# A mixture-of-experts layer in 24 tiles of two 64-row parts instead of 32 tiles of 128 rows

### Which function is being tuned?

```python
def hier_moe(h, w_coarse, b_coarse, w_fine, b_fine, w_gate, w_up, w_down):
    ...
    eid = grp * EXPERTS_PER_GROUP + fi
    gates = jnp.sum(jax.nn.one_hot(eid, N_EXPERTS, dtype=jnp.float32) * fw[..., None], axis=1)
    hid = jax.nn.silu(jnp.einsum('nd,edf->nef', hf, w_gate)) * jnp.einsum('nd,edf->nef', hf, w_up)
    hid = hid * gates.astype(hid.dtype)[..., None]
    return jnp.einsum('nef,efd->nd', hid, w_down).reshape(b, t, d)
```

### What was edited?

Each expert's row visits are padded to a multiple of 64, so 48 parts of 64 rows suffice. Tile j of 24 holds part j (side A, rows 0 to 63) and part j+24 (side B, rows 64 to 127). The transposes and the work on ScalarE and VectorE still take 128 rows at once; the products are done for each side by itself, on its 64 columns of the array and with its own expert's weights. Each side has two weight slots. Side A's matmuls read the slot at an address from a register; side B's read a fixed buffer, to which VectorE copies the slot's weights in every tile. Gate/up and down weights have semaphores of their own. Side B's slots lie where the rows are staged before the loop, so its first load waits until these are stored. The gather of rows has three buffers instead of four, and the loops are unrolled by six. In the sample softmax, the maximum is accumulated by the copies, and the exponential is taken in five pieces, each of which releases the transposes of its part.

```diff
-NTILE = (2 * TOK + NE * (P - 1)) // P
-W_SLOTS = 4
+HP = P // 2
+PARTS = (2 * TOK + NE * (HP - 1)) // HP
+NTILE = PARTS // 2
+UNROLL = 6
+W_SLOTS = 2
...
+    def gate_up(i, k):
+        slot = pe.value_load(m.meta[0:1, bass.ds(i * UNROLL + k, 1)], min_val=0, max_val=(W_SLOTS - 1) * W_SLOT)
+        pe.wait_ge(s["act_xe"], nth(i, k, 1) + base)
+        pe.wait_ge(s[f"ga_in{k % 2}"], nth(i, k, 2, 32) + 32 * (NTILE // 2) * l)
+        pe.wait_ge(s["dve_cg"], nth(i, k, 1) + base)
         for d in range(DT):
-            last = pe.matmul(ps[:, 2 + k % 2, :], v.xt[:, k % 2, d], v.w[:, bass.ds(slot + d * 512, 512)], start=(d == 0), stop=(d == DT - 1))
+            pe.matmul(ps[0:HP, 2 + k % 2, :], v.xt[:, k % 2, d, 0:HP], v.wa[:, bass.ds(slot + d * 512, 512)], start=(d == 0), stop=(d == DT - 1))
+            last = pe.matmul(ps[HP:P, 2 + k % 2, :], v.xt[:, k % 2, d, HP:P], v.wf[:, d * 512:d * 512 + 512], start=(d == 0), stop=(d == DT - 1))
         last.then_inc(s["pe_gu"], 1)
...
+        pe.wait_ge(s[f"da_in{k % 2}"], nth(i, k, 2, 16) + 16 * (NTILE // 2) * l)
+        pe.wait_ge(s["dve_cd"], nth(i, k, 1) + base)
         for c in range(2):
             for f in range(2):
-                last = pe.matmul(ps[:, 5 + c, :], v.hidt[:, k % 2, f], v.w[:, bass.ds(slot + (4096 + f * D + c * 512), 512)], start=(f == 0), stop=(f == 1))
+                at = 4096 + f * D + c * 512
+                pe.matmul(ps[0:HP, 5 + c, :], v.hidt[:, k % 2, f, 0:HP], v.wa[:, bass.ds(slot + at, 512)], start=(f == 0), stop=(f == 1))
+                last = pe.matmul(ps[HP:P, 5 + c, :], v.hidt[:, k % 2, f, HP:P], v.wf[:, at:at + 512], start=(f == 0), stop=(f == 1))
         last.then_inc(s["pe_dn"], 1)
...
+    def copy_gate_up(i, k):
+        slot = side_b(i, k)
+        settle()
+        dve.wait_ge(s[f"gb_in{k % 2}"], nth(i, k, 2, 32) + 32 * (NTILE // 2) * l)
+        if not first(i, k, 1):
+            dve.wait_ge(s["pe_gu"], nth(i, k - 1, 1) + base)
+        mark(dve.tensor_copy(v.wf[:, 0:4096], v.wb[:, bass.ds(slot, 4096)]), s["dve_cg"], nth(i, k, 1) + base)
+
+    def copy_down(i, k):
+        ...
+        mark(dve.tensor_copy(v.wf[:, 4096:6144], v.wb[:, bass.ds(slot + 4096, 2048)]), s["dve_cd"], nth(i, k, 1) + base)
...
+    with dve.Fori(1, NTILE // UNROLL) as i:
+        for k in range(UNROLL):
+            copy_gate_up(i, k)
+            up(i, k - 1)
+            copy_hid(i, k - 1)
+            copy_down(i, k - 1)
...
+    def weights(i, k):
+        early = isinstance(i, int) and UNROLL * i + k < W_SLOTS
+        which = [(side, w, of(i, k, 0, side, (W_SLOTS - 1) * W_SLOT), of(i, k, 1, side, NE - 1), of(i, k, 2, side, 1)) for side, w in enumerate((v.wa, v.wb))]
+        for side, w, slot, e, new in which:
+            if not early:
+                sp.wait_ge(s["dve_cg" if side else "pe_gu"], nth(i, k - W_SLOTS, 1) + base)
+            elif side and k == 0:
+                sp.wait_ge(s["hr_out"], 16 * TT * (l + 1))
+                sp.wait_ge(s["dve_steps"], step("dve_tok", l))
+            gate_up(i, k, side, w, "gb_in" if side else "ga_in", slot, e, new)
+        for side, w, slot, e, new in which:
+            if not early:
+                sp.wait_ge(s["dve_cd" if side else "pe_dn"], nth(i, k - W_SLOTS, 1) + base)
+            down(i, k, side, w, "db_in" if side else "da_in", slot, e, new)
...
-        act.wait_ge(s["dve_sm"], half + 1)
-        ch.mark(act.activation(v.ps, v.ps, ACT.Exp, bias=v.smx[:, 1:2], scale=SCALE, accum_out=v.srs[:, 0:1]), s["act_se"], half + 1)
+        for k, part in enumerate(score_parts(v)):
+            ch.mark(act.activation(part, part, ACT.Exp, bias=v.smx[:, 1:2], scale=SCALE, accum_out=v.part_sum[:, k:k + 1]), s["act_se"], 5 * half + k + 1)
...
-            ch.mark(dve.tensor_copy(v.ps[:, 512 * c:512 * c + n], ps[:, (4 + c % 2) if c < NCH else 6, 0:n]), s["dve_ss"], k + 1)
-        ch(dve.tensor_reduce(v.smx[:, 0:1], v.ps, AX, ALU.max))
+            ch.mark(dve.tensor_scalar(v.ps[:, 512 * c:512 * c + n], ps[:, (4 + c % 2) if c < NCH else 6, 0:n], 1.0, None, ALU.mult, ALU.max,
+                                      accum_out=v.part_mx[:, c:c + 1]), s["dve_ss"], k + 1)
+        ch(dve.tensor_reduce(v.smx[:, 0:1], v.part_mx, AX, ALU.max))
```

More of the change, by code:

```diff
@@ L1613, in pool_attend, with score_parts @@
                                     bass.IndirectOffsetOnAxis(ap=m.rows_past[:, col:col + 1], axis=0)).then_inc(s[f"kv_in{n % 3}"], 16)
+def score_parts(v):
+    return [v.ps[:, 1024 * k:1024 * (k + 1)] for k in range(4)] + [v.ps[:, PAST:PAST + NT]]
 def chunk_of(v, n, b, g):
@@ L1696, in turn_probs @@
             pe.wait_ge(s["act_pts"], NCH * half + c - 1)
+        pe.wait_ge(s["act_se"], 5 * half + c // 2 + 1)
         for g in range(CPG):
@@ L1721, in tensor_attend @@
         last.then_inc(s["pe_ss"], 1)
-        pe.wait_ge(s["act_se"], half + 1)
         turn_probs(half, 0)
@@ L1789, in scalar_attend @@
         act.wait_ge(s["dve_sm"], half + 1)
-        ch.mark(act.activation(v.ps, v.ps, ACT.Exp, bias=v.smx[:, 1:2], scale=SCALE, accum_out=v.srs[:, 0:1]), s["act_se"], half + 1)
+        if half:
+            act.wait_ge(s["dve_steps"], step("dve_osb", 0))
+        for k, part in enumerate(score_parts(v)):
+            ch.mark(act.activation(part, part, ACT.Exp, bias=v.smx[:, 1:2], scale=SCALE, accum_out=v.part_sum[:, k:k + 1]), s["act_se"], 5 * half + k + 1)
         for c in range(NCH):
@@ L1880, in vector_attend @@
             n = 512 if c < NCH else NT
-            ch.mark(dve.tensor_copy(v.ps[:, 512 * c:512 * c + n], ps[:, (4 + c % 2) if c < NCH else 6, 0:n]), s["dve_ss"], k + 1)
-        ch(dve.tensor_reduce(v.smx[:, 0:1], v.ps, AX, ALU.max))
+            ch.mark(dve.tensor_scalar(v.ps[:, 512 * c:512 * c + n], ps[:, (4 + c % 2) if c < NCH else 6, 0:n], 1.0, None, ALU.mult, ALU.max,
+                                      accum_out=v.part_mx[:, c:c + 1]), s["dve_ss"], k + 1)
+        ch(dve.tensor_reduce(v.smx[:, 0:1], v.part_mx, AX, ALU.max))
         ch.mark(dve.tensor_scalar(v.smx[:, 1:2], v.smx[:, 0:1], -SCALE, None, ALU.mult), s["dve_sm"], half + 1)
-        dve.wait_ge(s["act_se"], half + 1)
+        dve.wait_ge(s["act_se"], 5 * (half + 1))
+        ch(dve.tensor_reduce(v.srs[:, 0:1], v.part_sum, AX, ALU.add))
         ch(dve.reciprocal(v.srs[:, 1:2], v.srs[:, 0:1]))
@@ L1924, in moe_views @@
     v = Views()
-    v.w = m.at(WEXP, W_SLOTS * W_SLOT)
+    v.wa, v.wb, v.wf = m.at(WEXP, W_SLOTS * W_SLOT), m.at(WB_SLOTS, W_SLOTS * W_SLOT), m.at(WB_FIXED, W_SLOT)
     flat = m.hT.rearrange("p d t -> p (d t)")
[L1927 to L1931, removed]
+    v.x = flat[:, 0:3072].rearrange("p (b d) -> p b d", b=3)
+    v.xt = flat[:, 3072:5120].rearrange("p (b d r) -> p b d r", b=2, d=DT)
+    v.hid = flat[:, 5120:5632].rearrange("p (b f) -> p b f", b=2)
+    v.hidt = flat[:, 5632:6144].rearrange("p (b f r) -> p b f r", b=2, f=2)
+    v.y = flat[:, 6144:8192].rearrange("p (b d) -> p b d", b=2)
     v.wr, v.rb, v.lg = m.at(WR, DT, NLOG), m.at(RB, NLOG), m.at(LG, TT, NLOG)
@@ L1935, in moe_views @@
     v.w16 = [w[:, 8 + 4 * k:12 + 4 * k].rearrange("p k e -> p (k e)").rearrange("p (t g e) -> p t g e", t=TT, g=4) for k in range(2)]
-    v.w1 = [w[:, 16 + k, 0:TT] for k in range(8)]
+    v.w1 = [w[:, 16 + k, 0:TT] for k in range(6)] + [m.small[:, 330 + TT * k:330 + TT * (k + 1)] for k in range(2)]
     mk = m.at(MK, 8, TT * NE)
@@ L1943, in moe_views @@
     v.pm = m.rstd[:, 0:2 * PMS * P].rearrange("p (b n c) -> p b n c", b=2, n=PMS)
-    v.lgt, v.runs = m.at(PM, TOK), m.at(PM + NTILE * NE, TT + 1, NE)
+    v.lgt, v.runs = m.at(PM, TOK), m.at(PM + PARTS * NE, TT + 1, NE)
     v.jm = m.at(JM, 2 * TT, NTILE)
-    v.cmp = m.at(PM, NTILE, NE)
+    v.cmp = m.at(PM, PARTS, NE)
     v.stage = m.at(STAGED, TT, D)
@@ L1956, in result_at, with nth @@
     return ps[:, b:b + 4, :].rearrange("p b (h r) -> p (b h) r", h=2)
+def nth(i, k, per, unit=1):
+    return i * (UNROLL // per * unit) + unit * (k // per + 1)
 def pe_moe(pe, m, s, l):
@@ L1998, in pe_moe, with first, turn_x, turn_hid @@
     base = NTILE * l
[L2000 to L2004, removed]
+    def first(i, k, n=1):
+        return isinstance(i, int) and UNROLL * i + k < n
+    def turn_x(i, k):
+        pe.wait_ge(s[f"x_in{k % 3}"], nth(i, k, 3, 16) + 16 * (NTILE // 3) * l)
+        if not first(i, k):
+            pe.wait_ge(s["act_xe"], nth(i, k - 1, 1) + base)
         for d in range(DT):
-            last = pe.transpose(ps[:, d // 4, (d % 4) * P:(d % 4 + 1) * P], v.x[:, k, d * P:(d + 1) * P], m.ident)
+            last = pe.transpose(ps[:, d // 4, (d % 4) * P:(d % 4 + 1) * P], v.x[:, k % 3, d * P:(d + 1) * P], m.ident)
         last.then_inc(s["pe_xg"], 1)
-    def turn_hid(j, k):
-        pe.wait_ge(s["dve_hid"], j + (1 + base))
+    def turn_hid(i, k):
+        pe.wait_ge(s["dve_hid"], nth(i, k, 1) + base)
         for f in range(2):
@@ L2019, in gate_up, with down @@
         for d in range(DT):
```

(185 more changed lines are left out.)

24 lines of the change are left out of this document (12 added, 12 removed).

### What did one profiled run look like?

The page is one execution under the profiler, slowest core; times in us unless marked ns, Lnnn a source line. Parts: engine busy times, 40 slices in busy tenths (PEclk is TensorE's granted clock), DMA queues, the critical chain, the costliest instruction groups (busy, mean ns, idle before and its releaser), DMA issues.

```text
span 2429.0 us, 25525 instructions
## 1 busy us (share of the span) xinstructions
PE 1857.7 (76%) x8405; PEld 1030.9 (42%) x8406; DVE 919.7 (38%) x2215; ACT 665.0 (27%) x1008; POOL 208.4 (9%) x237
## 2 busy tenths in 40 slices
PE   3499995558765508977798699999933669999994
PEld 2355553444321104654465444444422334444443
DVE  2401226873658897742212500000047830000005
ACT  1301221004546605622201322222232222222212
POOL 0000000002210000024200000000030000000002
PEclk9699996678976658988899799999956779999996
DMA  5300001002267610056500498752150056688316
GB/s 222 131 0 2 5 6 30 8 11 52 67 211 275 246 35 1 1 176 246 174 0 2 162 326 315 289 199 95 52 186 4 2 213 215 224 301 295 147 52 223
DMA packets 150651, 315.66 MB, mean 130 GB/s; under 512 B 29709, under 2 KB 96777, under 8 KB 144409
## 3 DMA queue, kind: packets, MB, share of 16 engines
q1 hardware_dynamic: 114257, 186.04, 22.3%
q0 software_dynamic: 27088, 94.87, 11.3%
q10 hardware_dynamic: 9216, 33.56, 3.4%
HBM read 365.69 MB, written 48.58 MB: 171 GB/s over the span
## 4 chain that ended last, share of the span: by engine, by line
PE 46%; DVE 12%; DMA 4%; ACT 2%; issue 2%; POOL 1%; DVEq 0%; ACTq 0%; SPq 0%; POOLq 0%
PE ps L2020 18%; PE ps L2030 9%; PE ps L1752 5%; PE ps L2006 2%; DMA arena<-y_rows,slots 1%; PE ps L1633 1%; PE ps L1966 1%; PE ps L1691 1%; PE ps L1643 1%; PE ps L1665 1%; DVE arena L2448 1%; DMA arena<-in_cache_k_dram,rows_past 1%; DVE arena L2125 1%; DVE hT L564 1%; DVE arena L1420 1%
## 5 line engine op out<-in xcount | busy, mean ns | idle before, releaser
L2020 PE MATMUL ps<-arena,hT 128*128 x1024 | 455.4, 598 | 3.4 <-ACT hT L2077 3.4
L2020 PEld LDWEIGHTS ps<-arena,hT 128*128 128x128 f32 x1024 | 191.5, 192 | 221.9 <-issue 221.9
L2030 PE MATMUL ps<-arena,hT 128*128 x512 | 230.5, 593 | 2.3 <-ACT arena L2090 2.3
L2223 DVE TENSOR_TENSOR hT<-hT,ps 128x256 f32<-128x256 f32 x64 | 27.0, 421 | 466.9 <-ACT hT L2084 466.9
L437 PE MATMUL ps<-arena,hT 128*128 128x512 f32 (+5 forms) x576 | 172.9, 462 | 1.2 <-ACT arena L522 1.2
L2306 POOL DMA_INDIRECT hT<-h_rows,tok_of x64 | 60.2, 941 | 886.6 <-PE ps L2006 572.8
L2030 PEld LDWEIGHTS ps<-arena,hT 128*128 128x128 f32 x512 | 92.4, 190 | 95.5 <-issue 95.5
L2084 ACT ACTIVATE hT<-ps 128x256 f32<-128x256 f32 x64 | 24.6, 385 | 374.6 <-PE ps L2020 374.6
L437 PEld LDWEIGHTS ps<-arena,hT 128*128 128x128 f32 (+1 forms) x576 | 93.6, 183 | 75.4 <-issue 70.4
L1752 PE MATMUL ps<-hT,arena 128*128 128x352 f32 x384 | 116.4, 467 | 3.1 <-DMA arena<-in_w_out_dram 3.1
L2229 DVE COPY hT<-ps 128x256 f32<-128x256 f32 x64 | 27.2, 425 | 233.0 <-PE ps L2012 233.0
(11 more groups left out here) (455 smaller groups left out, 2598.6 us busy)
## 6 DMA issues: line engine op xcount, KB each, us to landing
arena<-in_w_gate_dram SPq DMA_DIRECT2D x64, 1024.0 KB
arena<-in_w_up_dram SPq DMA_DIRECT2D x64, 1024.0 KB
arena<-in_w_down_dram SPq DMA_DIRECT2D x64, 1024.0 KB
arena<-in_w_ada_dram SPq DMA_DIRECT2D x40, 1024.0 KB, 5.1
y_rows<-arena ACTq DMA_DIRECT2D x64, 512.0 KB, 3.7
arena<-in_w_ada_dram SPq DMA_DIRECT2D x4, 2048.0 KB, 23.3
h_rows<-arena SPq DMA_DIRECT2D x16, 512.0 KB, 3.4
arena<-in_w_in_dram SPq DMA_DIRECT2D x1, 5408.0 KB, 29.9
```

Source lines behind the costliest of these rows:

```text
L2020: last = pe.matmul(ps[:, 2 + k % 2, :], v.xt[:, k % 2, d], v.w[:, bass.ds(slot + d * 512, 512)], start=(d == 0), stop=(d == DT - 1))
L2030: last = pe.matmul(ps[:, 5 + c, :], v.hidt[:, k % 2, f], v.w[:, bass.ds(slot + (4096 + f * D + c * 512), 512)], start=(f == 0), stop=(f == 1))
```

### What were the times without the change?

| what | value |
|---|---|
| median of 3 runs | 2430.07 us (2429.91 to 2435.28) |
| profiled execution, its own time | 2430.85 us |
| its span | 2429.0 us |
| TensorE matmul busy | 1857.7 us, 76% |
| VectorE busy | 919.7 us, 38% |
| ScalarE busy | 665.0 us, 27% |
| gate/up products (L2020), both layers | 455.4 us busy |
| down products (L2030), both layers | 230.5 us busy |
| tile loop of the first layer | about 1397 to 1768 us |
| tile loop of the second layer | about 1997 to 2369 us |

### Faster or slower?

New time over old: 0.9953, so close to no change.

The changed kernel takes 2422.17 us (median of 5 runs, 2414.03 to 2423.22) beside 2431.98 us for the kernel before in the same comparison: a ratio of 0.9953, 95% interval 0.9942 to 0.9965. That is 0.5% faster, where the prediction had 2315 us and a range of 2250 to 2375.

A forecast was written before the change was run, and what follows sets the result against it. The prediction took TensorE to set the end of each mixture layer. From 2430 us it took 178 (loops) and 14 (softmax), added 70 (stalls) and 12 (later start): 2320 us; it predicted 2315, range 2250 to 2375.

The forecast's parts named there:

- Halves side by side: Mixture-layer matmuls: both column halves run together, as 128 matmuls on four column groups did at 134 ns each against 429 full-width.
- A tile of 11.5 us: Mixture loops: a two-part tile stays near 11.5 us; 24 tiles take 276 us, 89 us less per layer, 178 in all.
- VectorE's copies fit: Mixture tiles: 4.5 us of copies; only the 3.0 us one lies between gate/up products, where TensorE has 4.5 us other work.
- 35 us of stalls per layer: Mixture loops, weight loads: both sides changing needs 4 MB in 12 us against one tile of lead; 70 us in all.
- The rate: Weight loads in the mixture layers: the first window already runs at 325 GB/s with a DMA share of 0.93.
- 6 us per layer for a later start: Start of each mixture loop: side B's late first load and longer preparation add 6 us per layer, 12 in all.
- 14 us for the softmax: Sample softmax: gains the 4.4 us reduction and some 2.8 of the 3.7 us exponential per half, 14 us.
- Halves one after the other: Mixture tiles, rival: each tile gains 10.3 us, 24 tiles take 521 us, kernel about 2730 us; chance of slower 0.08.

### Why the prediction failed

**The main cause.** The weights were requested too late. With no weight loads after each side's first, the changed kernel takes 2291 us (one run) instead of 2422, so waiting for weights costs it 131 us. With the same bytes, slots and waits, but the next tile's gate/up loads issued before SyncE waits for down, it takes 2323 us: 99 of the 131 us hang on when the loads are issued. The prediction's own sum was 2320 us, 102 below the measured 2422; the stalls for weights make up 61 of these, the longer tile 24, the softmax 7 and the later start of the loops 5.

**Halves side by side: right.** The prediction took the 64-column matmuls on the two halves to run together, as narrower ones did before. The two sides' gate/up matmuls (768 records each) occupy the same 368 us. The Trainium skill says the same in "TensorE: Matmul & The Clock Gate", section "Part 3: Packing small matmuls — row/col tiling": matmuls on different tiles of the array run concurrently. This case's trace agrees: side B's matmul starts 0.01 us after side A's, and both last 0.59 us.

**A tile of 11.5 us: 0.5 us too short.** It is 12.0 us even with nothing to load. Each of the four stretches of a tile is about 0.15 us longer than before: gate/up 7.02 instead of 6.87, row transposes 1.02 instead of 0.87, down with its start 3.59 instead of 3.44, hidden transposes 0.37 instead of 0.22. At each boundary TensorE changes between full-width transposes and half-width matmuls; that this change is what costs is argued, not tested. Over 24 tiles and two layers, 12.0 instead of 11.5 us adds 24 us.

**VectorE's copies fit: right, with a price that was not seen.** The copies of side B's weights, put at 4.5 us per tile, take 2.29 and 1.23 us, and with no loads to wait for, TensorE is busy without a gap after the start of the loop. But they make side B's weights due earlier: from the start of the gate/up copy, once the weights have landed, to TensorE's first gate/up product it took 3.7 to 4.0 us.

**35 us of stalls per layer: the step that failed.** The prediction set a change of both sides at once, 4 MB in 12 us at 325 GB/s, against one tile of lead, and from there estimated 35 us without showing how. The stalls were 57 and 74 us, and it was the lead that was wrong. It was about 7 us for side A, not 12: SyncE first waits for down of two tiles back, then reads six numbers from memory into registers (4.4 us in the median), and only then issues the next tile's gate/up loads, about 5 us after down's. For side B it was some 4 us less, because of VectorE's copy.

So changes of one side, for which the prediction named no cost, stalled too, and cost more than those of both. Side A's load took about 8.6 us from its issue to the first product, side B's landed 9 to 11 us after its issue, and both sides' together 17 to 18 us after the first. Of the 131 us above 12.0 us per interval, 34 lie in the three intervals that end with a change of both sides (6 to 14 us each), 51 in the seven of side B alone (4 to 9 us each) and 28 in the fifteen of side A alone (1 to 3.5 us each). The other 18 us lie in the first interval of each layer and in those that follow a wait, with some steps at the lower clock.

The rate was judged rightly: in the 17 us in which both sides' weights came, the queue moved 335 GB/s (5.7 MB, down's loads among them). But soon after, it moved 8 GB/s for 13 us, and over the 60 us around 228. With the better order, the same 60 us had 299 GB/s.

When just the register reads were moved ahead of the wait for down, 28 us were gained. The stalls of side A alone fell from 28 to 9 us; those of side B alone stayed, at 51 and 53 us. With the gate/up loads ahead of down's they fell to 0 and 7 us. The time of that kernel, 2323 us, is near the forecast by luck: its stalls are 31 us in all, not 70, and its tile is 12.0 us, not 11.5.

**The clock.** The prediction had no term for it. After a wait for side B's weights or for both sides', three to six of TensorE's gate/up steps are 0.85 us apart instead of 0.43, at the 1.2 GHz level (granted clock 0.50), which adds about 2 us: an interval after a long one is 13.1 to 14.7 us instead of 12.0. In the stretches of the loop with the most stalls the mean granted clock was 0.78 to 0.92; without loads it was 1.00 after the start of the loop. The Trainium skill describes this in "TensorE: Matmul & The Clock Gate", section "HAM oscillation — how this bites in real kernels": an engine that waits for DMA between bursts starts each burst cold. The trace agrees for these waits, at 0.84 us for steps that otherwise last 0.42; behind most waits for side A alone (1.7 us) the steps stayed 0.43 us apart.

**6 us per layer for a later start: 8 and 9 us.** The prediction allowed this for side B's late first load and longer preparation. From the start of the output projection to the first gate/up product, the time went from 194.9 to 202.9 us; from the first layer's last store to the second's first product, from 228.9 to 237.8 us.

**14 us for the softmax: 7 us.** The prediction expected it from a maximum accumulated by the copies and an exponential in five pieces. Put into the old kernel alone they took 2426.2 beside 2433.1 us. TensorE's wait for the exponential did fall by 13.6 us. But ScalarE takes the five pieces ahead of its copies of the transposed probabilities, and TensorE now waits 5.8 us for the first of these in the two halves.

**Halves one after the other.** This rival, priced at 2730 us, did not happen, as the 12.0 us of an undisturbed tile show.

### What carries over to other kernels?

When a change makes a loop faster and its buffers fewer, do not only divide bytes by rate: find in the issuing engine's own timeline when each load leaves, counting its waits in program order and the reads of addresses between them, and compare that lead with the time one load takes to land. An average DMA share does not tell whether loads are late or slow: look at the stretch of one wait and at the pauses beside it. Here the queue ran at 335 GB/s in the wait and at 8 behind it. An engine that issues loads for several consumers should issue the most urgent one first and read the next addresses before it waits.

### What did the runs show of the hardware?

Reading six numbers from memory into registers held SyncE for 3.3 to 5.4 us, 4.4 in the median, much more than issuing a 1 MB load mostly did (0.4 us, or 0.09 us where the load's condition was false). Where both sides changed within the loop, side B's two loads, right behind side A's, took 1.2 to 3.2 us each to issue.

GpSimd's issue of a row gather took 0.94 us in the kernel before and 1.63 us on average in the kernel after, 2.06 us where it ran beside VectorE's 2.29 us copy. The Trainium skill states in "SBUF — State Buffer", section "SBUF: two separate sides", that a float32 copy within SBUF keeps GpSimd from writing its DMA descriptors while it runs; the trace agrees in direction, and in the loops it cost nothing: TensorE waited for a gather once in each layer, before the first tile.

Two half-width float32 matmuls of 512 columns with different weights and moving data ran in the time of one (0.43 us from pair to pair).
